# The last pair of experts of each layer one by one, its row block in column halves, and the first unit's experts chosen in two eights

### What does this kernel compute?

```python
def _peer(xn, w_q, subkeys, u_tab, v_tab):
    ...
    q = (t @ w_q).reshape(n_tok, PEER_HEADS, 2, SUB_DIM)
    sc = jnp.einsum("thpd,hpnd->thpn", q, subkeys).astype(jnp.float32)
    sv, si = lax.top_k(sc, PEER_TOPK)
    cand = (sv[:, :, 0, :, None] + sv[:, :, 1, None, :]).reshape(n_tok, PEER_HEADS, PEER_TOPK * PEER_TOPK)
    ...
    top_v, pos = lax.top_k(cand, PEER_TOPK)
    idx = jnp.take_along_axis(cidx, pos, axis=-1)
    g = jax.nn.softmax(top_v, axis=-1)
    ...
        u = jnp.take(u_tab, ic, axis=0)
        h = jnp.einsum("cd,ced->ce", xc, u)
        a = gc.astype(xc.dtype) * jax.nn.gelu(h, approximate=False)
        return jnp.einsum("ce,ced->cd", a, jnp.take(v_tab, ic, axis=0))

def second_block(x, ..., final_norm_g):
    for i in range(DEPTH_2):
        ...
        x = x + _peer(_rmsnorm_2(x, ffn_norm_g[i]), peer_w_q[i], peer_subkeys[i], peer_u[i], peer_v[i])
    return _rmsnorm_2(x, final_norm_g)
```

### What does the change do?

The last pair of each layer (both experts of the last group of the last unit) goes through gelu, gate and diagonal one expert at a time. TensorE signals after the first 512 columns of the last expert. VectorE adds these 512 to x while TensorE does the others, ScalarE squares each half by itself, VectorE adds the two sums in the first step of the root, and scales the rows in two halves. In layer 0 TensorE turns the first four blocks of columns after the first half; in layer 1 each half is stored by its own DMA. In the first unit of each layer the best eight experts are chosen, turned into row numbers and released to the gathers, and then the second eight; the negated maximum that the softmax needs comes after both. In layer 1 a copy of attention queries stands between the two eights.

```diff
+def pair_value(layer, n, i=0):
+    return layer * (UNITS * UNIT_GROUPS + 1) + n + i + 1
...
# SyncE
-            for t in range(TILES):
-                sp.wait_ge(xn_done, step(6, t))
-                sp.dma_start(out[t * P:(t + 1) * P], xn[:, t]).then_inc(out_stored, 16)
+            sp.wait_ge(xn_done, step(6, 0))
+            sp.dma_start(out[0:P], xn[:, 0]).then_inc(out_stored, 16)
+            sp.wait_ge(xn_half, 2)
+            sp.dma_start(out[P:2 * P, 0:512], xn[:, 1, 0:512]).then_inc(out_stored, 16)
+            sp.wait_ge(xn_done, step(6, 1))
+            sp.dma_start(out[P:2 * P, 512:D], xn[:, 1, 512:D]).then_inc(out_stored, 16)
...
# GpSimd
-                    pool.wait_ge(expert_ready, unit + 1)
+                    pool.wait_ge(expert_ready, unit + layer + (1 if unit == UNITS * layer else 2))
                     for g in range(UNIT_GROUPS):
+                        if unit == UNITS * layer and g == UNIT_GROUPS // 2:
+                            pool.wait_ge(expert_ready, unit + layer + 2)
...
# ScalarE
+            def norm_in_halves(layer):
+                act.wait_ge(x_half, layer + 1)
+                nc.scalar.activation(xn[:, 1, 0:512], x[:, 1, 0:512], ACT.Square, accum_out=small[:, 56:57]).then_inc(sumsq_half, 1)
+                act.wait_ge(x_added, (6, 10)[layer])
+                nc.scalar.activation(xn[:, 1, 512:D], x[:, 1, 512:D], ACT.Square, accum_out=sumsq[:, 1:2]).then_inc(sumsq_done, 1)
...
+                    each = 1 if n == UNITS * UNIT_GROUPS - 1 else GROUP
+                    for i in range(GROUP // each):
+                        lo, hi = e0 + i * each, e0 + (i + 1) * each
+                        act.wait_ge(dots_done, pair_value(layer, n, i))
+                        nc.scalar.activation(act_e[:, b, lo:hi], dot[:, b, lo:hi], ACT.Gelu).then_inc(gelu_done, 1)
...
# TensorE
-            def turn(n, t, src):
+            def turn(n, t, src, halves=False):
                 for c in range(KC):
+                    if halves and c == KC // 2:
+                        pe.wait_ge(xn_done, step(4, 1))
...
+                            if n - base * UNIT_GROUPS == UNITS * UNIT_GROUPS - 1 and e == TOPK - 1 and s == 0:
+                                last.then_inc(out_half, 1)
...
-            pe.wait_ge(xn_done, step(4, 1))
-            turn(3, 1, xn)
+            pe.wait_ge(xn_half, 1)
+            turn(3, 1, xn, halves=True)
...
# VectorE, in norm
+                    dve.wait_ge(sumsq_half, halves + 1)
+                    link(nc.vector.tensor_scalar(small[:, 57:58], small[:, 56:57], 1.0 / D, EPS, ALU.mult, ALU.add))
+                    dve.wait_ge(sumsq_done, step(k, t))
+                    link(nc.vector.scalar_tensor_tensor(out=m, in0=sumsq[:, t:t + 1], scalar=1.0 / D, in1=small[:, 57:58],
+                                                        op0=ALU.mult, op1=ALU.add))
...
+                for part in (slice(0, D),) if halves is None else (slice(0, 512), slice(512, D)):
...
# VectorE, in peer
+                def first_experts(r):
+                    half, sel = slice(8 * r, 8 * r + 8), (sel_i, sel_j)
+                    if r:
+                        linked(nc.vector.match_replace(cand, sel_v[:, 0:8], cand, LOWEST))
+                    linked(nc.vector.max(sel_v[:, half], cand))
+                    linked(nc.vector.max_index(sel_p[:, half], sel_v[:, half], cand))
...
+                    nc.vector.tensor_tensor(expert[:, 0, half], key_ij[:, 0, half], key_ij[:, 1, half], ALU.add).then_inc(expert_ready, 1)
...
-                topk_pairs()
-                topk_onehots()
-                topk_experts(0)
+                first_experts(0)
                 if layer:
                     queries2_out(1, 1, psD)
+                first_experts(1)
+                first_largest()
+                if layer:
                     attend(1)
                 gates(0)
...
-                tile_out(1)
-                norm((4, 6)[layer], 1, (None, 4)[layer], xn)
+                dve.wait_ge(out_half, layer + 1)
+                nc.vector.tensor_tensor(x[:, 1, 0:512], psB[:, 0:512], x[:, 1, 0:512], ALU.add).then_inc(x_half, 1)
+                dve.wait_ge(ring_free, RING_GROUPS + UNIT_GROUPS * (base + UNITS))
+                nc.vector.tensor_tensor(x[:, 1, 512:D], psB[:, 512:D], x[:, 1, 512:D], ALU.add).then_inc(x_added, 1)
+                norm((4, 6)[layer], 1, (None, 4)[layer], xn, halves=layer)
```

More of the change, by code:

```diff
@@ L292, in build @@
         sumsq_done = sem("sumsq_done")
+        x_half = sem("x_half")
+        sumsq_half = sem("sumsq_half")
+        xn_half = sem("xn_half")
+        out_half = sem("out_half")
         xn_done = sem("xn_done")
@@ L480, in _ @@
             sp.dma_start(gain_row[:], A["final_norm_g_2"].partition_broadcast(P)).then_inc(gain_loaded, 16)
-            for t in range(TILES):
-                sp.wait_ge(xn_done, step(6, t))
-                sp.dma_start(out[t * P:(t + 1) * P], xn[:, t]).then_inc(out_stored, 16)
-            sp.wait_ge(out_stored, 16 * TILES)
+            sp.wait_ge(xn_done, step(6, 0))
[4 more added lines that the diff above has]
+            sp.dma_start(out[P:2 * P, 512:D], xn[:, 1, 512:D]).then_inc(out_stored, 16)
+            sp.wait_ge(out_stored, 48)
         @block.gpsimd
@@ L661, in mix @@
                 def mix(unit, g):
-                    n = unit * UNIT_GROUPS + g
+                    n = (unit - base) * UNIT_GROUPS + g
                     b, e0 = unit % 2, g * GROUP
[L665 to L676, removed]
+                    each = 1 if n == UNITS * UNIT_GROUPS - 1 else GROUP
[3 more added lines that the diff above has]
+                        nc.scalar.activation(act_e[:, b, lo:hi], dot[:, b, lo:hi], ACT.Gelu).then_inc(gelu_done, 1)
+                        act.wait_ge(gelu_done, pair_value(layer, n, i))
+                        if g == 0:
+                            act.wait_ge(gate_ready, unit + 1)
+                        for e in range(lo, hi):
+                            last = nc.scalar.activation(coef[:, b, e:e + 1], act_e[:, b, e:e + 1], ACT.Copy, scale=gate[:, b, e:e + 1])
+                        last.then_inc(coef_done, 1)
+                        act.wait_ge(coef_done, pair_value(layer, n, i))
+                        if i == 0:
+                            act.wait_ge(ring_free, unit * UNIT_GROUPS + g + 1)
+                        for e in range(lo, hi):
+                            nc.scalar.activation(diag[:, e % RING], ident, ACT.Copy, scale=coef[:, b, e:e + 1]).then_inc(diag_done, 1)
                 for n in range(UNITS * UNIT_GROUPS):
@@ L698, in peer @@
                         values_out(0)
+                norm_in_halves(layer)
                 if layer == 0:
                     nc.scalar.activation(small[:, 60:61], ident[:, 0:1], ACT.Exp)
-                act.wait_ge(x_added, (6, 10)[layer])
-                norm((4, 6)[layer], 1)
             act.wait_ge(x_added, 3)
@@ L1247, in _, with norm @@
             link = chain.link
-            def norm(k, t, gains, dst):
-                dve.wait_ge(sumsq_done, step(k, t))
+            def norm(k, t, gains, dst, halves=None):
                 m, y, z = meansq[:, t:t + 1], root[:, t:t + 1], rinv[:, t:t + 1]
-                link(nc.vector.tensor_scalar(m, sumsq[:, t:t + 1], 1.0 / D, EPS, ALU.mult, ALU.add))
+                if halves is None:
+                    dve.wait_ge(sumsq_done, step(k, t))
+                    link(nc.vector.tensor_scalar(m, sumsq[:, t:t + 1], 1.0 / D, EPS, ALU.mult, ALU.add))
+                else:
+                    dve.wait_ge(sumsq_half, halves + 1)
+                    link(nc.vector.tensor_scalar(small[:, 57:58], small[:, 56:57], 1.0 / D, EPS, ALU.mult, ALU.add))
+                    dve.wait_ge(sumsq_done, step(k, t))
+                    link(nc.vector.scalar_tensor_tensor(out=m, in0=sumsq[:, t:t + 1], scalar=1.0 / D, in1=small[:, 57:58],
+                                                        op0=ALU.mult, op1=ALU.add))
                 link(nc.vector.tensor_scalar(y.bitcast(U32), m.bitcast(U32), 1, None, ALU.logical_shift_right))
@@ L1261, in norm @@
                     link(nc.vector.scalar_tensor_tensor(out=to, in0=z, scalar=-3.0 * scaled * scaled, in1=y, op0=ALU.add, op1=ALU.mult))
-                if gains is None:
-                    nc.vector.tensor_scalar(dst[:, t], x[:, t], z, None, ALU.mult).then_inc(xn_done, 1)
-                else:
+                if gains is not None:
                     dve.wait_ge(gain_loaded, 16 * gains)
-                    nc.vector.scalar_tensor_tensor(out=dst[:, t], in0=x[:, t], scalar=z, in1=gain_row[:],
-                                                   op0=ALU.mult, op1=ALU.mult).then_inc(xn_done, 1)
+                for part in (slice(0, D),) if halves is None else (slice(0, 512), slice(512, D)):
+                    if gains is None:
+                        last = nc.vector.tensor_scalar(dst[:, t, part], x[:, t, part], z, None, ALU.mult)
+                    else:
```

(45 more changed lines are left out.)

### Where does the old version spend its time?

How to read it: one execution, slowest core, us unless ns; L and a number is a source line. 1 busy time by engine, 2 the same in 40 slices (tenths; PEclk the granted TensorE clock), 3 DMA queues, 4 the chain that set the end, 5 groups by cost and what they waited for, 6 DMA issues and landing times.

```text
span 1911.6 us, 18597 instructions
## 1 busy us (share of the span) xinstructions
PE 1648.4 (86%) x6184; PEld 962.1 (50%) x6184; DVE 1047.8 (55%) x2676; ACT 554.5 (29%) x1665; POOL 595.9 (31%) x533
## 2 busy tenths in 40 slices
PE   7999999998779988887988768898999888887776
PEld 5888886975335444443543325743554443332322
DVE  2211202224676666676776643676676667676664
ACT  1211000102333433333333323332333433333332
POOL 1000000001444443344444420133444443544442
PEclk9999999999999999999999998999999998899999
DMA  8444333565999999999999984699999999999996
GB/s 223 128 131 157 114 132 132 185 244 221 412 398 403 421 417 417 417 420 419 401 422 405 415 331 158 250 368 413 421 419 415 409 422 418 394 420 421 416 417 278
DMA packets 150350, 640.44 MB, mean 335 GB/s; under 512 B 9956, under 2 KB 47988, under 8 KB 84461
## 3 DMA queue, kind: packets, MB, share of 16 engines
q0 software_dynamic: 75504, 543.01, 69.3%
q1 hardware_dynamic: 74748, 96.23, 15.2%
HBM read 638.10 MB, written 1.11 MB: 334 GB/s over the span
## 4 chain that ended last, share of the span: by engine, by line
PE 46%; DMA 31%; DVE 9%; issue 6%; ACT 4%; POOL 3%; DVEq 0%; POOLq 0%; SPq 0%; ACTq 0%
DMA arena<-in_peer_uv,arena 30%; PE ps L1118 18%; PE ps L793 9%; DVE arena L1506 5%; PE ps L813 5%; POOL arena L532 3%; PE ps L781 3%; PE ps L995 3%; PE ps L824 2%; PE ps L1051 2%; PE ps L770 2%; ACT arena L676 1%; ACT arena L671 1%; DMA wbuf<-in_w_in 1%; ACT arena L666 1%
## 5 line engine op out<-in xcount | busy, mean ns | idle before, releaser
L1118 PE MATMUL ps<-arena 128*128 128x512 f32 x2048 | 977.6, 624 | 217.2 <-ACT arena L676 217.1
L532 POOL DMA_INDIRECT arena<-in_peer_uv,arena x512 | 583.4, 1139 | 1089.9 <-PE ps L1118 591.8
L1506 DVE CUSTOM_DVE_ANT_0 arena<-xn,arena 128x1024 f32<-128x1024 f32 x512 | 622.3, 1225 | 374.1 <-DMA arena<-in_peer_uv,arena 362.8
L1118 PEld LDWEIGHTS ps<-arena 128*128 128x128 f32 x2048 | 386.2, 198 | 752.2 <-issue 400.0
L666 ACT ACTIVATE arena<-arena 128x2 f32<-128x2 f32 x256 | 52.2, 204 | 822.9 <-DVE arena L1506 822.7
L676 ACT ACTIVATE arena<-const,arena 128x128 f32<-128x128 f32 x512 | 177.5, 393 | 8.3
L793 PE MATMUL ps<-hT,wbuf 128*128 128x256 f32 x704 | 153.0, 379 | 1.1 <-DMA wbuf<-in_w_in 1.1
L793 PEld LDWEIGHTS ps<-hT,wbuf 128*128 128x128 f32 x704 | 133.5, 190 | 19.5 <-issue 1.5
L671 ACT ACTIVATE arena<-arena 128x1 f32<-128x1 f32 x512 | 123.3, 288 | 8.4
L995 PEld LDWEIGHTS ps<-hT,wbuf 128*128 128x128 f32 x736 | 88.3, 192 | 19.0 <-issue 18.0
L995 PE MATMUL ps<-hT,wbuf 128*128 128x128 f32 x736 | 88.7, 275 | 0.8 <-ACT hT L555 0.8
(11 more groups left out here) (158 smaller groups left out, 1155.9 us busy)
## 6 DMA issues: line engine op xcount, KB each, us to landing
wbuf<-in_w_in SPq DMA_DIRECT2D x36, 512.0 KB, 6.6
wbuf<-in_w_in SPq DMA_DIRECT2D x7, 2048.0 KB, 8.9
wbuf<-in_conv_w_in SPq DMA_DIRECT2D x6, 2048.0 KB, 7.8
wbuf<-in_peer_w_q SPq DMA_DIRECT2D x6, 2048.0 KB, 8.6
arena<-in_peer_uv,arena POOLq DMA_INDIRECT x512, 10.9
wbuf<-in_attn_w_qkv SPq DMA_DIRECT2D x3, 2048.0 KB, 28.7
wbuf<-in_w_out SPq DMA_DIRECT2D x2, 2048.0 KB, 10.4
wbuf<-in_conv_w_out SPq DMA_DIRECT2D x2, 2048.0 KB, 7.9
```

Source lines behind the costliest of these rows:

```text
L532: pool.indirect_dma_start(ring[:, e % RING], None, A["peer_uv"], bass.IndirectOffsetOnAxis(ap=expert[:, unit % 2, e:e + 1], axis=0))\
L1118: last = mm(ps[t][:, s * 512:(s + 1) * 512], diag[:, e % RING], ring[:, e % RING, D + s * 512:D + (s + 1) * 512], start=False, stop=False, ...
L1506: last = nc.vector.tensor_tensor_reduce(out=ring[:, e % RING, 0:D], in0=xn[:, v // PEER_HEADS], in1=ring[:, e % RING, 0:D], scale=1.0, sca ...
```

### What were the times without the change?

| quantity | value |
|---|---|
| time, median of 3 runs (lowest, highest) | 1907.48 us (1905.75, 1909.24) |
| the profiled execution's own time | 1913.54 us |
| its span | 1911.6 us |
| granted TensorE clock, mean | 0.971 |
| busy share of PE, DVE, ACT, POOL | 86%, 55%, 29%, 31% |
| bytes moved by DMA | 640.44 MB, of which the gathers 543.01 MB |
| chain that ended last: the gathers' DMA, PE L1118, DVE L1506 | 30%, 18%, 5% of the span |

### Faster or slower?

Run time stayed within half a per cent, down by 0.22%.

| quantity | before | changed |
|---|---|---|
| time, median of 13 runs (lowest, highest) | 1909.24 us (1905.75, 1913.08) | 1904.76 us (1902.45, 1907.58) |
| ratio, 95% interval | 1 | 0.9978 (0.9970 to 0.9985) |
| the profiled execution's own time, span | 1913.54, 1911.6 us | 1906.50, 1904.7 us |
| granted TensorE clock, mean | 0.971 | 0.976 |

The change makes the kernel faster by 0.22%, 4.2 us with an interval of 2.9 to 5.7 us (0.0022, 0.0015 and 0.0030 of 1909.24 us). The forecast was 6.9 us. The two profiled spans do differ by 6.9 us, but single executions of one kernel are several us apart, so that this figure can't be taken for the gain; it has to be built up from stretches that are steady.

The account below looks back on a forecast made before the run. The prediction took the gathers' DMA to bound each layer and single-engine chains its ends. Savings of 3.4 us (layer 0) and 3.5 us (layer 1), about 6.9 us, gave 1900.6 us, between 1897.8 and 1904.0 us.

Parts of the forecast that it names:

- The gathers' DMA sets the pace inside a layer: Inside a layer the gathers' DMA sets the pace, and the change doesn't touch that.
- the ends are single-engine chains: At the two ends of each layer the chain of waits runs over single engines; the change acts there.
- The pair one by one: At either layer end, half of the last pair's 3.71 us of matmuls saved, 1.85 us, plus about 0.2 us gate and gelu.
- Adding, squaring and scaling the rows in column halves: At either layer end, add and square leave only their second half behind the last matmul: 0.6 and 0.5 us less.
- a store of half the bytes: End of layer 1: may save 0.5 us of the 3.0 us between the scaling's end and the span's end.
- Layer 0's halves: End of layer 0: turning starts after half the 0.77 us scaling, 0.4 us more; gain expected to be kept through the attention.
- Choosing the first unit's experts in two eights: First unit of each layer: first gathers start some 3 us sooner, but this buys nothing.
- The shifted gaps: Attention between layers: TensorE loses its clock, 18 us of matmuls stretch by two thirds, 12 us added; slower given 0.04.

### Why the kernel became faster, and by less than forecast

The main cause of the measured 4.2 us is that the last two experts of each layer no longer go as a pair. The time from the start of the last dot (VectorE's product of the last expert's u with the rows) to the end of TensorE's last matmul (read at the start of the add that waits for it) fell from 6.21 to 4.69 us at both layer ends, 3.0 us in all, and with the pair alone restored the kernel stood at 0.9993 of the time before (0.9984 to 1.0002) instead of 0.9978. The rest, by the traces, is the row block in halves at the end of layer 1: from the last matmul to the end 7.55 us instead of 8.83 us. Together that is 4.3 us, of 6.9 us forecast.

- **The gathers' DMA sets the pace inside a layer, and the ends are single-engine chains.** Right inside a layer and for the end of layer 1: 655.63 and 655.13 us lie between the first and last dots of layer 1 before and after. Behind layer 0 the chain is not one of engines alone, as told below.
- **The pair one by one saves 1.85 us of matmuls and 0.2 us of gelu and gate at either end.** The mechanism was right, the size was not: 1.52 us, not 2.05 us. The forecast took it that the first expert's four matmuls would be done while the second's rows land. But the pair ahead still held TensorE: the sixteen matmuls of the last four experts ran without a gap for 7.15 us, and the last expert's waited 0.65 us with their diagonal ready. With the last two pairs taken one by one the gap appeared and the stretch fell to 4.30 us. The Trainium skill (TensorE: Matmul & The Clock Gate, "Step-by-step: what each phase is for") states that matmuls stay in program order; the trace agrees, in this 0.65 us.
- **Adding, squaring and scaling the rows in column halves saves 1.0 us at the end of layer 1, and a store of half the bytes 0.5 us.** Nearly right: 1.28 us for 1.5 us. The last store goes out 0.7 us after its sister.
- **Layer 0's halves save the same and 0.4 us in the turning, and all of it is kept through the attention.** This step failed. The turning did start 1.14 us sooner after the last matmul (4.20 us for 5.34), but nothing of it arrived. The forecast followed TensorE's work and took the idle wait ahead of the output projection for a part that would move along with it. That wait ends when the attention's output weights land. They share the DMA engines with four other loads, three of 2 MB and one of 1 MB, that start when the last pair has been summed; the DMA is busy for 0.90 of the stretch, and moves 9.43 MB in it, all that the five loads hold. The load of these weights itself starts behind TensorE's matmuls for the attention's values, which free its buffer, and with the halves it did start sooner, 19.56 us for 20.16 us after the last matmul, but then took longer, 10.96 us for 10.56 us. From the last matmul of layer 0 to the first product with these weights it took 30.72 us before and 30.52 us after, and 30.65 us with layer 0's rows whole again (the kernel then took 1903.45 us), while the idle wait was 4.27 us with layer 0's rows whole and 5.09 us with the halves. The same stretch spreads over 29.03 to 30.74 us in seven kernels, without order by whole rows or halves, so that some tenths can't be excluded. With one 2 MB load moved behind the weights the product came after 26.21 us, when 7.34 MB had been moved, and the kernel took 1899.58 us instead of 1904.76 us. So layer 0's end counts only up to its last matmul, because that is what starts the four loads that the weights have to share the DMA with. The Trainium skill (DMA: Bandwidth & Descriptors, "Queues, rings and completion order") states that a DMA engine takes turns between the queues that have work. The traces agree that loads of different queues slow each other: the same weights took 10.9 us beside the second bias load and 7.8 us without it. How the turns are taken no run here shows.
- **Choosing the first unit's experts in two eights buys nothing.** Right. The first gather of layer 0 started 2.8 us sooner, and the first pair's matmuls 0.1 us. In layer 1 the first gather started 22.60 us ahead of the first dots instead of 19.87 us. The eights alone gave 0.9996 of the time before, and the change without them 0.9978, as with them. The reasons given, ScalarE's table load in layer 0 and VectorE's attention in layer 1, are read from the traces and were not tried one by one.
- **The shifted gaps might cost TensorE its clock between the layers.** This did not decide it: from layer 0's last matmul to the output projection the granted clock was 0.78 before and after, and the projection's first product took 3.62 us at 0.54 before and 3.72 us at 0.52 after.

The forecast of 1900.6 us also started from 1907.48 us, the median of three runs; thirteen gave 1909.24 us. So 1.8 us of the distance between forecast and measured time are the starting point and not the change.

### What carries over to other kernels?

Where a tail is shortened, ask what starts at each event of it. A saving behind the event that starts the next stage's loads is lost if those loads are what the next stage waits for; an idle wait in the chain is then the place to look, not the work around it. And an engine that works in order must be free of the piece ahead before a finer last piece gains its full share.

### What did the runs show of the hardware?

Four matmuls of 128x512 in float32 took 1.79 us within an unbroken run of sixteen and 2.00 us alone behind 0.48 us of idle time. Four of the output projection ran in 1.96 us at a granted clock of 1.00 behind 2.59 us of idle TensorE, and in 3.72 us at 0.52, near the lower of the two levels (1.2 GHz), behind 5.68 us; so the shorter wait gave back 1.76 us more than its own length. In the six other kernels the same four took 3.62 to 3.75 us at 0.50 to 0.54, behind 3.48 to 7.44 us of idle time.

Five loads of together 9216 KB, four started with layer 0's last matmul and the fifth 18.0 to 20.5 us behind it, were all landed 29.03 to 30.74 us behind that matmul in seven kernels; started sooner, the fifth took longer, 8.8 to 10.6 us in the kernels that started it 20.2 to 20.5 us behind and 11.0 to 12.7 us in the others.
